# Two blocks of a hybrid network on one core: reordering work at the end of the projections, the attention jobs, the step product and the state of the scan

### Which function is being tuned?

```python
proj = h @ w_in
q, k, v, qi, ki, wi, z, xbc, dt_raw, g_attn, g_ssd = split(proj)
q, k, qi, ki = apply_partial_rope(...)                 # on each
rel = relu(einsum('bqhd,bsd->bqhs', qi, ki))           # 8 index heads of 64
score = einsum('bqhs,bqh->bqs', rel, wi)               # causal; the 64 best keys are kept
a = softmax(q k / sqrt(128), selected keys) @ v        # 8 heads, 2 key heads
xbc = silu(causal_dwconv(xbc, conv_w, conv_b))
dt = softplus(dt_raw + dt_bias); A = -exp(a_log)       # 32 scan heads
# scan in two chunks of 128 tokens, 4 groups of 8 heads, state of 128:
# y_diag = (C B^T * exp(seg(dt*A))) @ (x*dt);  state = B^T @ (decay * x*dt)
# y_off  = C @ state_before * exp(cumsum(dt*A))
b = rmsnorm((y_diag + y_off + x*d_skip) * silu(z)) * norm_w
merged = sigmoid(g_attn) * (a @ w_proj_attn) + sigmoid(g_ssd) * (b @ w_proj_ssd)
out = merged @ w_out
```

### Which lines change?

Four moves, each made in both layers. (1) The last flush of the query projection comes behind the first four of the sixteen index scores. (2) The first two pieces of the attention gate are emitted ahead of the flush of the keys. (3) The step product `dt` is taken out of the start of the scan part and emitted, one token tile at a time, in the two rounds of the attention pipeline that follow the last gate piece; it uses the held bank, its tile moves ahead in the weight plan, and the small operations on it still run at the start of the scan part. (4) In each scan group the transpose and copy into `brow` come ahead of the gate product `z`.

```diff
--- before.py
+++ after.py
@@ -807,9 +807,9 @@
     K.plan_tile(("kv", l), win, 0, KD, COL["k"], 512)
     for n in range(2):
         K.plan_tile(("ga", l, n), win, 0, KD, COL["ga"] + 512 * n, 512)
+    K.plan_tile(("dt", l), win, 0, KD, COL["dt"], SHEADS)
     for n in range(2):
         K.plan_tile(("pa", l, n), A["w_proj_attn"][l], 0, KD, 512 * n, 512)
-    K.plan_tile(("dt", l), win, 0, KD, COL["dt"], SHEADS)
     for n in (4, 5, 0, 1, 2, 3):
         K.plan_tile(("xbc", l, n), win, 0, KD, COL["xbc"] + 512 * n, 512)
         if n < 4:
@@ -970,11 +970,11 @@
         qs = [rotated(4, "cosa", "sina", HD // 4, HD, put_heads(qT, 4 * n, ready, HD ** -0.5)) for n in range(2)]
         K.tokens_later(("q", l, 0), xT, TT, hdeps, qs[0])
 
-        K.flush()
-
         last = [None, None]
         for t in range(TT):
             for h in range(IH):
+                if (t, h) == (0, 4):
+                    K.flush()
                 b = K.banks.next()
                 r = relu.next()
                 p0 = 64 * (h % 2)
@@ -1037,7 +1037,23 @@
 
             for n in range(2):
                 yield from K.tokens_pieces(("ga", l, n), xT, TT, hdeps, use_gate(n), held, 2)
+            i, wd, landed = K.take(("dt", l))
+            for t in range(TT):
+                @block.tensor
+                def _(pe):
+                    for due in K.due(pe, landed, *held.free):
+                        pe.wait_ge(*due)
+                    for k in range(KD):
+                        ins = pe.matmul(held.t[:, 64 * t:64 * t + SHEADS], xT(k, t), wd[:, k, :], start=(k == 0), stop=(k == KD - 1))
+                    K.mt = K.pe.mark(ins.then_inc(K.pe.sem, 1))
+                steps.append((held.t[:, 64 * t:64 * t + SHEADS], K.mt))
+                if t == TT - 1:
+                    K.give(i, K.mt)
+                yield
+        steps = []
         beside = gates()
+        next(beside)
+        next(beside)
         K.flush()
         for t in range(TT):
             @block.vector
@@ -1060,7 +1076,6 @@
                                      [vt[:, i, g * HD:(g + 1) * HD] for i in range(t + 1)], nk,
                                      score[:, t, 0:nk], 0, rows, ready, [last[t]]))
         pipeline(jobs, 7, beside)
-        K.banks.bufs.append(held)
         for t in range(TT):
             @block.scalar
             def _(act):
@@ -1078,9 +1093,10 @@
                 return K.mg
             K.tokens_out([("pa", l, n)], lambda k, t: oT[:, k, t * P:(t + 1) * P], TT, attended, use)
         K.settle()
-
-
-def first_ssd(K, l, hT, hdeps, acc, cols, rows, ada, gate, spare):
+    return held, steps
+
+
+def first_ssd(K, l, hT, hdeps, acc, cols, rows, ada, gate, spare, held, steps):
 
     block = K.block
     with ExitStack() as ctx:
@@ -1194,7 +1210,8 @@
                     v.wait_ge(*due)
                 K.md = K.dve.mark(v.tensor_tensor(d(W2), d(W2), d(DTV), ALU.mult).then_inc(K.dve.sem, 1))
             small.extend([K.md, K.me])
-        K.tokens_out([("dt", l)], xT, TT, hdeps, use_dt)
+        held.free = [use_dt(t, bank, mk) for t, (bank, mk) in enumerate(steps)]
+        K.banks.bufs.append(held)
 
 
         convd = {}
@@ -1269,6 +1286,12 @@
                     K.mz = K.act.mark(act.activation(zs[:, t, :], bank, ACT.Silu).then_inc(K.act.sem, 1))
                 zm[t] = K.mz
                 return K.mz
+            bm = []
+
+            def use_b(bank, mk):
+                bm.append(K.copy(0, brow[:, :], bank[:, 0:P], mk, *prev))
+                return bm[0]
+            K.transposed([BT[:, 0:P]], use_b, convd[16 + g], *prev)
             K.tokens_out([("z", l, g)], xT, TT, hdeps, use_z)
 
             hv = lambda a: a.rearrange("p (h d) -> p h d", h=HPG)
@@ -1294,15 +1317,11 @@
                 K.transposed([xbcT[:, ch, t * P:(t + 1) * P] for ch in chs], use, *[convd[c] for c in chs], *prev)
             yield
 
-            def use_b(bank, mk):
-                K.mb = K.copy(0, brow[:, :], bank[:, 0:P], mk, *prev)
-                return K.mb
-            K.transposed([BT[:, 0:P]], use_b, convd[16 + g], *prev)
             b = K.banks.next()
 
             @block.tensor
             def _(pe):
-                for due in K.due(pe, K.mb, xm["dec"], *b.free):
+                for due in K.due(pe, bm[0], xm["dec"], *b.free):
                     pe.wait_ge(*due)
                 K.mp = K.pe.mark(pe.matmul(b.t[:, :], brow[:, :], xdec[:, :], start=True, stop=True).then_inc(K.pe.sem, 1))
             sm = K.copy(1, state[:, :], b.t[:, :], K.mp, *prev)
@@ -1817,8 +1836,8 @@
             else:
                 hready = following.ready
                 following = second.latent_rows(diag, stat)
-            first_attention(K, l, hT, hready, acc, second.xc)
-            merged = first_ssd(K, l, hT, [*hready(0), *hready(1)], acc, cols, rows, ada, second.xc, flat[:, TT * D:])
+            held, steps = first_attention(K, l, hT, hready, acc, second.xc)
+            merged = first_ssd(K, l, hT, [*hready(0), *hready(1)], acc, cols, rows, ada, second.xc, flat[:, TT * D:], held, steps)
             if l == 0:
                 spread_bias(K)
             first_ffn(K, l, x, hT, cols, merged, ada, following, second if l else None)
```

### Where does the old version spend its time?

The page is one execution under the profiler, slowest core; times in us unless marked ns, Lnnn a source line. Parts: engine busy times, 40 slices in busy tenths (PEclk is TensorE's granted clock), DMA queues, the critical chain, the costliest instruction groups (busy, mean ns, idle before and its releaser), DMA issues. The chain is left out here.

```text
span 3188.2 us, 34231 instructions
## 1 busy us (share of the span) xinstructions
PE 2901.0 (91%) x13990; PEld 1724.4 (54%) x13990; DVE 1054.8 (33%) x2733; ACT 563.2 (18%) x1264; POOL 200.5 (6%) x367
## 2 busy tenths in 40 slices
PE   7999999999999999999999799999829997888884
PEld 4576547854576647865576554444414564333331
DVE  3443423413443524523464321212141253111112
ACT  2232311101222312102252100000000231000000
POOL 0000130000000000000000000000020010000001
PEclk9999999999999999999999899999959998999997
DMA  6257446344256437441300399999953115999995
GB/s 225 81 191 252 152 149 233 116 146 158 81 192 239 161 116 272 154 153 61 125 28 36 157 414 429 425 426 428 419 173 114 71 54 235 427 425 429 426 427 234
DMA packets 183269, 720.05 MB, mean 226 GB/s; under 512 B 16032, under 2 KB 25216, under 8 KB 158016
## 3 DMA queue, kind: packets, MB, share of 16 engines
q1 hardware_dynamic: 163600, 667.51, 53.5%
q0 software_dynamic: 19216, 50.24, 4.9%
q10 hardware_dynamic: 288, 0.01, 0.0%
HBM read 694.02 MB, written 25.53 MB: 226 GB/s over the span
## 5 line engine op out<-in xcount | busy, mean ns | idle before, releaser
L2355 PE MATMUL bank<-wslot,xgT 128*64 128x512 f32 x1040 | 479.9, 617 | 81.4 <-DMA wslot<-in_moe_w_up 70.7
L2356 PE MATMUL bank<-wslot,xgT 128*64 128x512 f32 x1040 | 480.7, 618 | 0.0
L538 PE MATMUL bank<-h1T,wslot 128*128 128x256 f32 x2176 | 479.0, 382 | 0.0
L538 PEld LDWEIGHTS bank<-h1T,wslot 128*128 128x128 f32 x2176 | 415.1, 192 | 58.5 <-issue 2.0
L2355 PEld LDWEIGHTS bank<-wslot,xgT 128*64 128x64 f32 x1040 | 142.3, 142 | 357.0 <-issue 357.0
L2372 DVE TENSOR_TENSOR hid<-gs,bank 64x512 f32<-64x512 f32 x65 | 67.7, 1042 | 521.4 <-ACT gs L2366 521.4
L2410 PE MATMUL bank<-wslot,aT 128*64 128x512 f32 x1040 | 230.4, 595 | 1.5 <-DVE aT L612 1.5
L2330 PEld LDWEIGHTS bank<-sel,hT 128*128 128x128 f32 x1600 | 185.8, 196 | 39.9 <-issue 25.2
L2330 PE MATMUL bank<-sel,hT 128*128 128x128 f32 x1600 | 192.0, 281 | 14.5 <-DVE sel L2309 14.5
L2356 PEld LDWEIGHTS bank<-wslot,xgT 128*64 128x64 f32 x1040 | 142.3, 142 | 16.6 <-issue 16.6
L2410 PEld LDWEIGHTS bank<-wslot,aT 128*64 128x64 f32 x1040 | 72.7, 137 | 135.3 <-issue 131.8
(11 more groups left out here) (374 smaller groups left out, 3477.7 us busy)
## 6 DMA issues: line engine op xcount, KB each, us to landing
wslot<-in_moe_w_gate SPq DMA_DIRECT2D x65, 2048.0 KB, 16.8
wslot<-in_moe_w_up SPq DMA_DIRECT2D x65, 2048.0 KB, 12.4
wslot<-in_moe_w_down SPq DMA_DIRECT2D x65, 2048.0 KB, 13.6
wslot<-in_w_in SPq DMA_DIRECT2D x36, 2048.0 KB, 8.9
wslot<-in_w_ada SPq DMA_DIRECT2D x24, 2048.0 KB, 8.2
wslot<-in_ffn_w_up SPq DMA_DIRECT2D x20, 2048.0 KB, 9.3
y_rows<-yo POOLq DMA_DIRECT2D x130, 128.0 KB, 7.7
wslot<-in_w_proj_ssd SPq DMA_DIRECT2D x8, 2048.0 KB, 9.4
```

The costliest lines, as they stand in the source:

```text
L538: ins = pe.matmul(b.t[:, 0:width], w[:, k, j * P:(j + 1) * P], xT(k), start=(k == 0), stop=(k == kc - 1))
L2355: pe.matmul(bk.t[other, :], xt.t[:, k, mine], wg[:, k, :], start=(k == 0), stop=(k == KD - 1))
L2356: ins = pe.matmul(bk.t[mine, :], xt.t[:, k, mine], wu[:, k, :], start=(k == 0), stop=(k == KD - 1))
```

### How fast was the old version?

| | before |
|---|---|
| median of 3 runs | 3188.62 us (3188.59 to 3191.61) |
| the profiled execution, own time | 3190.29 us |
| its span in the profile | 3188.2 us |
| PE (TensorE) busy | 2901.0 us, 91% |
| DVE (VectorE) busy | 1054.8 us, 33% |
| ACT (ScalarE) busy | 563.2 us, 18% |
| POOL (GpSimd) busy | 200.5 us, 6% |
| weight queue (q1) | 667.51 MB, 53.5% of 16 DMA engines |

### Did it help?

Run time stayed within half a per cent, down by 0.35%.

The changed kernel took 3177.47 us (median of 7 runs, 3175.71 to 3180.16) against 3188.59 us before (7 runs, 3181.70 to 3201.97): ratio 0.9965, 95% interval 0.9953 to 0.9977, which is 0.35% or 11.1 us faster.

The account below looks back on a forecast made before the run. PE, busy almost without a gap, was taken to bound the mixer. Per layer 4.3 - 0.4 - 0.5 + 3.9 = 7.3 us, 14.6 for both, with 3174.5 us predicted, between 3167 and 3183.

Parts of the forecast that it names:

- the step product: Attention rounds and scan start: 4.8 us moves into rounds, 2.4 returns, PE stalls 2.8; net loss 0.4 us a layer.
- the decay row: Scan groups: PE's waits for `brow`, 5.2 us a layer, nearly all return; 1.3 lost in first group; net gain 3.9.
- The keys' flush: Attention, flush of keys: two gate pieces cover PE's 2.83 us idle and keep the clock; gain 4.3 us a layer.
- The query flush: Query projection's last flush: 1.61 us wait becomes about 3.3 us idle, mostly returned by later scores; loss 0.5 a layer.
- The rest only shifts: Everything outside the changed places: the work there only moves in time, with no gain or loss set.
- The strongest way to be slower: Low clock over dense products and attention projection in the mixer: 4 to 8 us a layer, about 3195 us; slower: 0.03.

### Why was the prediction right, and where its steps missed?

The time was forecast at 3174.5 us, between 3167 and 3183, and was 3177.47. The gain is smaller than forecast, 11.1 us against 14.1 (the terms as stated add up to 14.6), and the largest miss is one step, by about 5.5 us in one layer.

What a move gained is read from the traces, one profiled execution of each kernel: by how much a stretch of PE's work, from one instruction to another, is shorter than the same stretch in the kernel before. From the start of the mixer to the feed-forward part, in both layers, this comes to 11.7 us.

That the total came so near is partly luck. Over both layers the step product missed by 6.0 us (6.8 lost where 0.8 were set), and the two gate pieces gave 7.4 us where 8.6 were set. Against this the decay row gave 9.5 us where 7.8 were set, and 3.3 us came in the stretch with the sums over the steps, which no step of the forecast had: with the step product back in its old place, that stretch does the same work as before and still gained 1.6 us a layer. Why it did stays open.

**The main cause of the gain is the decay row,** that is, the transpose and copy into `brow` ahead of the gate product `z`. The forecast was that the waits of PE for this copy, 10.3 us in eight places, would nearly all return, less 1.3 us a layer where the transpose must now wait for the last vector step of the features; net 3.9 us a layer. Right, and a little low: the scan gave back 6.25 us a layer and 1.52 were lost ahead of it, net 4.7 us, 9.5 us in all. With this move alone the kernel was 6.3 us faster (ratio 0.9982, 0.9973 to 0.9991), and with it alone undone the changed kernel was no faster than the one before (ratio 1.0002, 0.9993 to 1.0011). The term was mis-sized because the idle time in the profile, 10.3 us, is not all that the old place cost: in a group where PE was idle for 1.60 us, the state's product started 1.87 us behind its transpose (309.47 and 311.34 us in layer 0), and the transpose by its new neighbours takes 0.11 us.

**The keys' flush.** The forecast was that two pieces of the gate product ahead of the flush would cover the 2.83 us of idle time and save 1.5 us of slow clock. (The four products behind the wait ran at a granted clock of 0.64; the 0.71 of the forecast is that of their first 2.0 us.) The wait went. With the step product left where it was, the stretch from the second query product to the attention's projection gained 3.7 us a layer, against 4.3 forecast. The clock's share is not shown: with the pieces taken away again the wait returned, 2.82 us, yet the four products behind it took 1.88 us in both layers and not the 2.82 of the kernel before. The kernel was then 6.6 us slower than the changed one (ratio to the kernel before 0.9988, 0.9977 to 0.9999).

**The step product: the step that missed.** The forecast set its 4.8 us in the attention jobs against a gain at the start of the scan, and allowed 2.8 us of stall behind the step chains (the chains of small operations on the two token tiles), net -0.4 us a layer. Its own terms, a chain of 11.5 us that starts 2 us sooner beside 7.7 us of work, give 1.8 us of stall and not 2.8. Against the changed kernel with the step product back in its old place, the move cost 0.9 us in layer 0 and 5.9 us in layer 1. In the jobs the products were cheaper than forecast (1.87 us for one of the two tiles, 5.1 us lost in both layers where 9.6 were set). In layer 0 the stall was 1.65 us, as the chain of the first tile requires. In layer 1 it was 6.40 us. The first tile's chain lasted no longer than in layer 0 (5.33 us against 5.38); the forecast had looked only at when the data of the sums are ready, and not at which PSUM bank the sums write. In layer 1 they drew the held bank, the one set aside for the gate pieces and now also for both step tiles, whose release was tied to the end of both tiles' chains, at 893.5 us, although the last operation that reads the bank had begun at 888.75 us. With another bank drawn in layer 1, the wait was 1.51 us and the kernel took 3167.91 us, 9.6 us less than the changed one. With the step product back in its old place it took 3169.12 us. So this move made the changed kernel slower. With the bank settled it is worth nothing against the old place: over both layers 5.2 us are spent in the jobs and 5.1 us returned at the sums. The Trainium skill, PSUM — Partial Sum Buffer, in the section on bank collisions, asks for semaphores that guard PSUM by bank and 32-partition quadrant, by bank in the simple version, and not by address. The program guards by bank; no run here shows a collision, and the 6.40 us are the price of releasing the bank at the end of the second tile's chain and not at its last read. A release at that read was not run.

**The query flush.** The forecast was an idle time of 3.3 us in place of 1.61, of which most returns, for a loss of 0.5 us a layer. The idle time was 3.12 to 3.16 us in every kernel that had the move. The loss came to 1.06 us over both layers in the changed kernel, as forecast, but by luck. What comes behind the idle time is not steady: the remaining scores of layer 1 ran at a granted clock of 0.65, a mix of the two levels of 1.2 and 2.4 GHz, and the stretch lost 1.21 us; in layer 0 the clock stayed at 1.00 and it gained 0.15. In the four other kernels that had the move, the stretch lost 1.2 to 2.7 us in each layer, 3.1 to 4.5 us over both. With the flush back ahead of the scores the stretch lost nothing, but the whole kernel was not measurably faster (ratio 0.9965 both), so its price in the time is not settled.

The granted clock of the changed kernel in layer 1, in and behind that idle time (window, us, busy us of PE, PEld, DVE, ACT and POOL with instructions, clock, DMA share, GB/s):

```profile
766.60:770.80 4.20, 1.15 (x9) 0.69 (x8) 3.38 (x9) 1.92 (x5) 0.00 (x0) 1.00 0.21 31
771.60:775.90 4.30, 4.30 (x26) 3.31 (x25) 3.00 (x6) 2.10 (x6) 0.00 (x0) 0.65 0.02 4
```

**The rest only shifts** was forecast, and is true of the work and not of the clock. The projection behind the scan in layer 0 took 27.70 us before and 29.40 us after, behind the same 1.91 us of idle time; its first 9.5 us ran at 0.82:

```profile
405.53:415.00 9.47, 9.47 (x18) 4.07 (x19) 0.00 (x0) 0.00 (x0) 7.69 (x15) 0.82 0.75 263
415.00:434.80 19.80, 19.80 (x48) 8.77 (x47) 1.38 (x2) 0.00 (x0) 0.00 (x0) 1.00 0.30 106
```

**The strongest way to be slower** was said to be a low clock over dense products, behind the two new idle times and over the attention's projection behind the narrow step products, 4 to 8 us a layer. (Added to the forecast, that ends between 3182 and 3190 us, not at 3195.) It came true in small part. The projection took 27.70 us in both kernels; in one layer of the kernel without the two pieces ahead it took 1.7 us longer. Behind the new idle times the changed kernel lost about 0.9 us over the scores of layer 1, and 1.7 and 1.5 us over the features of layers 0 and 1 (5.39 and 5.18 us for 16 products that take 3.70 at full clock).

### What carries over to other kernels?

When a product moves, ask three things of its new place: when its inputs are ready, which buffer it will draw there, and which event frees that buffer. A rotation of buffers makes the answer differ between two passes through the same code, so read each pass by itself; and free a buffer with its last reader, not with the end of the chain behind it (here the last read began 4.8 us before the release; no run tried the earlier one). An in-order engine's wait is best covered by independent work emitted just ahead of it, and the work to take is what needs nothing that is made later: here a transpose whose input had long been ready in all groups but the first, and two pieces of a product whose weights had landed.

### What did the runs show of the hardware that was not expected?

The same idle time of PE does not always lower the clock. Behind 2.82 us of waiting, four products of 512 columns took 1.88 us in one kernel and 2.82 us in another. Behind 3.1 us of waiting, the next 24 products of the scores took 3.45 us in layer 0 of the changed kernel and 4.34 us in its layer 1. The Trainium skill, TensorE: Matmul & The Clock Gate, part 1, states that the number of products that run at the low clock at a kernel's start varies from run to run of the same kernel. The two layers of one execution differ here in the same manner, in the middle of the kernel; no kernel here was traced twice. Each such event was worth about 1 to 2 us here. A difference of one or two microseconds between two kernels is therefore read from the stretch in which it arises, and not from the span: in the executions profiled, what lay behind the two mixers added between -5.3 us and +4.7 us to the difference from the kernel before, with the same instructions in the same order on PE.
